# Mixture-of-experts weight ring: where the loading queue waits for the previous expert's landing

### What does this kernel compute?

```python
def swiglu(x, w_gate, w_up, w_down):
    return (jax.nn.silu(x @ w_gate) * (x @ w_up)) @ w_down

def moe(u, ...):                       # u [1056, 1024], top 8 of 64 experts per token
    ...
    # tokens sorted by expert, each expert's list padded to blocks of 128
    xb = u_pad[buf_t].reshape(NB, 128, 1024)
    def expert_block(args):
        xblk, e = args
        return swiglu(xblk, exp_w_gate[e], exp_w_up[e], exp_w_down[e])   # 1024x256, 1024x256, 256x1024, f32
    yb = lax.map(expert_block, (xb, block_e)).reshape(NB * 128, 1024) * buf_w[:, None]
    routed = jnp.zeros_like(u_pad).at[buf_t].add(yb)[:T]
    return routed + swiglu(u, sh_w_gate, sh_w_up, sh_w_down)
```

### What was edited?

SyncE's order within one expert's reload is altered. Before, SyncE waited for the landing of expert e - 1 and counted it ready ahead of every part of expert e. Now it reads the block count, waits for `up_done` of e - 4, issues gate and up of e, then waits for the landing of e - 1 and counts it, then waits for `down_done` of e - 4 and issues down of e. With 64 experts and four slots the second loop, which is taken out, ran zero times.

```diff
-            def reload(e, s, blocks_before):
+            def reload(e, s, blocks_before, loads_before):
                 wait_before_addressed(sp, up_done, blocks_before, sp_passed)
                 load_part(k, sp, e, s, 0)
                 load_part(k, sp, e, s, 1)
+                sp.wait_ge(weights_loaded[(s - 1) % NW], loads_before * 48)
+                sp.sem_inc(weights_ready, 1)
                 wait_before_addressed(sp, down_done, blocks_before, sp_passed)
                 load_part(k, sp, e, s, 2)
...
             with sp.Fori(0, (E_N - NW) // NW) as i:
                 for s in range(NW):
-                    sp.wait_ge(weights_loaded[(s - 1) % NW], (i + (1 if s == 0 else 2)) * 48)
-                    sp.sem_inc(weights_ready, 1)
                     before = sp.value_load(k.end_tab[0:1, bass.ds(i * NW + s, 1)], min_val=1, max_val=NBLK)
-                    reload(i * NW + (NW + s), s, before)
-            for e in range(NW + (E_N - NW) // NW * NW, E_N):
-                sp.wait_ge(weights_loaded[(e - 1) % NW], ((e - 1) // NW + 1) * 48)
-                sp.sem_inc(weights_ready, 1)
-                before = sp.value_load(k.end_tab[0:1, e - NW:e - NW + 1], min_val=1, max_val=NBLK)
-                reload(e, e % NW, before)
+                    reload(i * NW + (NW + s), s, before, i + (1 if s == 0 else 2))
```

### What did one profiled run look like?

The page is one execution under the profiler, slowest core; times in us unless marked ns, Lnnn a source line. Parts: engine busy times, 40 slices in busy tenths (PEclk is TensorE's granted clock), DMA queues, the critical chain, the costliest instruction groups (busy, mean ns, idle before and its releaser), DMA issues. The chain is left out here.

```text
span 2873.5 us, 31350 instructions
## 1 busy us (share of the span) xinstructions
PE 2733.5 (95%) x10346; PEld 1615.7 (56%) x10347; DVE 1058.7 (37%) x1633; ACT 572.4 (20%) x1076; POOL 827.1 (29%) x996
## 2 busy tenths in 40 slices
PE   7997999997999899999999898999999999999996
PEld 4564888864676556666666566444444444444443
DVE  3333333334657578832111373322222222222224
ACT  3213333324434200011000130111111111111112
POOL 1000222112434000000000012665655555565553
PEclk8998999998999999999999999999999999999998
DMA  6621000021010111211201220788877888888874
GB/s 241 230 95 25 16 16 23 16 56 44 23 44 23 42 33 33 74 33 48 80 22 64 89 105 3 282 275 272 244 234 209 269 282 292 288 258 267 292 242 138
DMA packets 162802, 382.19 MB, mean 133 GB/s; under 512 B 24595, under 2 KB 111711, under 8 KB 134793
## 3 DMA queue, kind: packets, MB, share of 16 engines
q1 hardware_dynamic: 130449, 311.52, 30.4%
q0 software_dynamic: 32256, 69.33, 10.6%
HBM read 339.65 MB, written 72.94 MB: 144 GB/s over the span
## 5 line engine op out<-in xcount | busy, mean ns | idle before, releaser
L2567 PE MATMUL ps<-big 128*128 x1536 | 678.3, 595 | 5.5 <-SPq L2494 4.7
L2567 PEld LDWEIGHTS ps<-big 128*128 128x128 f32 x1536 | 286.1, 191 | 328.9 <-issue 328.9
L2519 POOL DMA_INDIRECT big<-u_rows,big x384 | 393.2, 1024 | 170.0 <-issue 84.9
L1760 PE MATMUL ps<-big 128*128 128x352 f32 x1152 | 346.8, 461 | 5.7 <-SPq L1696 5.7
L2577 PE MATMUL ps<-big 128*128 x768 | 345.4, 593 | 0.8 <-ACT big L2631 0.8
L2672 DVE SCALAR_TENSOR_TENSOR big<-big,ps 128x256 f32<-128x256 f32 x96 | 64.0, 667 | 652.6 <-ACT big L2621 652.4
L1760 PEld LDWEIGHTS ps<-big 128*128 128x128 f32 x1152 | 220.3, 191 | 128.5 <-SPq L1696 6.1
L2577 PEld LDWEIGHTS ps<-big 128*128 128x128 f32 x768 | 146.2, 190 | 183.9 <-issue 183.9
L849 PE MATMUL ps<-big 128*128 128x352 f32 x576 | 205.8, 464 | 2.0 <-DMA big<-in_w_in 1.9
L2535 POOL DMA_INDIRECT y_rows<-big x96 | 155.8, 1623 | 146.8 <-issue 82.0
L1304 PE MATMUL ps<-big 128*128 128x352 f32 x576 | 185.4, 470 | 10.2 <-DVE big L1524 7.5
(11 more groups left out here) (554 smaller groups left out, 2991.8 us busy)
## 6 DMA issues: line engine op xcount, KB each, us to landing
big<-in_exp_w_gate SPq DMA_DIRECT2D x64, 1024.0 KB
big<-in_exp_w_up SPq DMA_DIRECT2D x64, 1024.0 KB
big<-in_exp_w_down SPq DMA_DIRECT2D x64, 1024.0 KB
big<-in_ada_w SPq DMA_DIRECT2D x24, 1024.0 KB, 8.0
big<-in_w_in SPq DMA_DIRECT2D x48, 512.0 KB, 4.1
big<-in_w_in SPq DMA_DIRECT2D x6, 1024.0 KB, 5.3
big<-in_w_branch SPq DMA_DIRECT2D x24, 256.0 KB, 4.5
big<-u_rows,big POOLq DMA_INDIRECT x384, 5.6
```

Of the source, the lines that this page charges most:

```text
L1760: ins = pe.matmul(ps[:, c, 0:CW], ring_g[:, q % 2, j, :], k.hT[:, j, c * CW:(c + 1) * CW], start=(j == 0), stop=(j == KT - 1))
L2519: g.indirect_dma_start(out=x_rows[:, u, x * 256:(x + 1) * 256], out_offset=None, in_=u_quarters, in_offset=bass.IndirectOffsetOnAxis(idx_i ...
L2567: ins = pe.matmul(ps[:, 2 + u, :].rearrange("p (g f) -> p g f", f=FF), xT[:, u, j, :], gate_up[:, j], start=(j == 0), stop=(j == KT - 1))
```

### How fast was the old version?

| what | value |
| --- | --- |
| time, median of 3 runs | 2877.73 us (2874.3 to 2880.58) |
| the profiled execution's span | 2873.5 us |
| TensorE busy | 2733.5 us (95%) |
| GpSimd busy | 827.1 us (29%) |
| VectorE busy | 1058.7 us (37%) |
| HBM read, written | 339.65 MB, 72.94 MB |
| gate/up matmuls (L2567) | 1536 of 595 ns mean: 678.3 us |
| down matmuls (L2577) | 768 of 593 ns mean: 345.4 us |

### Faster or slower?

Run time stayed within half a per cent, down by 0.31%.

The changed kernel takes 2868.59 us (median of 6 runs, 2867.45 to 2872.99) against 2878.68 us for the kernel before (6 runs, 2873.28 to 2881.42). The ratio is 0.9969, with a 95% interval of 0.9955 to 0.9982: 5.2 to 13.0 us faster, clear of noise, and inside the range that was forecast.

A forecast was written before the change was run, and what follows sets the result against it. The prediction took TensorE, about 10.5 us a block, to set the pace in the experts' stretch. Its gain was 4.68 + 3.03 = 7.7 us (0.27%); it expected 2869.5 us, between 2863 and 2878.

The forecast's parts named there:

- TensorE sets the pace, and all else that the change frees is off the path: Experts' stretch: TensorE needs about 10.5 us a block; what the change frees elsewhere is off the path, TensorE being busy.
- the queue drains between two experts when gate of e waits for the landing of e - 1: One-block experts: SyncE issues e only once e - 1 has landed, 12 us apart or more, so the ring runs dry.
- the load of one expert into its slot, a reload, would become 1 to 2 us shorter: Half dozen short experts ahead of 2323 us: 1 to 2 us per reload, together more than the missing 4.68 us.
- the sum: TensorE's path in the experts' stretch: wait of 4.68 us plus 3.03 us of aftermath, 7.7 us or 0.27% gained.
- the slowed group behind the wait counts with it: The 16 matmuls after TensorE's wait took 10.06 us, 3.03 more than the usual 7.03, and this is gained too.
- counting the previous expert's landing later, after the wait for the next slot, costs nothing: SyncE counts e - 1 after waiting for up of e - 4; TensorE needs it two experts later, so no cost.
- The way to a slower kernel, denser loads that hold up the accumulating stores: Store cycles passing 10.5 us by 0.5 us over 40 blocks: near 2890 us; slower by over 0.2% had chance 0.10.

### Why was the prediction right, and the step that was mis-sized?

**Main cause.** The kernel became faster because one wait of TensorE for expert weights went away, 4.68 us long, and with it the slow clock behind it: the 16 matmuls after the wait took 10.06 us in place of 7.03 us. Together that is 7.71 us; the experts' stretch went from 1022.19 to 1014.41 us, 7.78 us less. The timed runs put the change at 5.2 to 13.0 us (ratio 0.9955 to 0.9982). With the new order only where experts 24 to 35 are loaded into their slots, the 12 loads around the wait, the stretch took 1014.65 us; with the new order everywhere but there, a wait of 2.04 us stood in the same place and the kernel came out at 0.9990 of the time before (0.9980 to 1.0000). These two runs show where the cost sat; its size differs from one execution to the next.

**That TensorE sets the pace, and all else that the change frees is off the path: right.** SyncE waited 544.4 us for landings before and 154.7 us after, 390 us less, and the kernel gained about 8 us. A block takes TensorE 10.52 us in both kernels.

**That the queue drains between two experts when gate of e waits for the landing of e - 1: right.** In the kernel before, the DMA engines moved nothing from 2328.5 to 2330.0 us, between two experts' loads; in the kernel after they were 1.00 to 1.02 busy from 2320 to 2340 us. To end the pause altogether was not needed: with the block count read and the slot waited for ahead of the landing, but nothing issued early, the engines still moved nothing for 0.5 us, and the wait was gone all the same (2870.51 us, ratio 0.9979).

**That the load of one expert into its slot, a reload, would become 1 to 2 us shorter: the step that was mis-sized.** Over experts 28 to 33 a reload came every 14.21 us before and every 10.47 us after, 3.74 us less, and it stops there because TensorE, at 10.52 us a block, releases no slot sooner. The prediction worked its 1 to 2 us out from no row. The DMA engines stood still for 1.5 us, but ran thin on both sides of it: from 2326 to 2332 us they moved 140 GB/s on average, against 362 GB/s in the kernel after from 2330 to 2340 us, which comes to some 3.7 us of lost transfer, an estimate from these two figures (6 us times 1 - 140/362). The prediction also did not name SyncE's own work between landing and issue, which is a part of that gap: the block count was read there (0.6 us with its address steps), and that read now stands ahead of the wait. Moving the read and the wait for the slot ahead, with nothing issued early, brought the period to 12.82 us. Reading the count twice in the old order made the kernel slower by 0.26%, with four waits of 9.42 us in all; reading it twice in the new order cost nothing (0.9971). The mistake did not touch the sum, since the sum was bounded by the wait and not by the loads.

**That the slowed group behind the wait counts with it: right.** In the stretch behind the wait the granted clock was 0.50, the lower of the two levels, 1.2 GHz, and back at 1.00 from 2336 us on. The Trainium skill, "TensorE: Matmul & The Clock Gate", section "HAM oscillation — how this bites in real kernels", tells of a matmul kernel in which matmuls that waited for a DMA start again at the lower clock. The trace agrees for the wait of 4.68 us. Not every wait brought it: behind the one of 2.04 us, 16 matmuls took 7.13 us.

**That counting the previous expert's landing later, after the wait for the next slot, costs nothing: right.** No wait of TensorE for weights is left in the kernel after.

**The way to a slower kernel, denser loads that hold up the accumulating stores: did not come.** GpSimd's wait for stores went from 137.9 to 138.3 us, ScalarE's from 25.1 to 29.3 us, and neither reached TensorE.

**What stays open.** The forecast time of 2869.5 us is not quite its own sum: 2877.73 - 7.7 is 2870.0 us, and no term gives the other 0.5 us. That the sum came so near is in part luck: it took the wait of one execution for all of them, and with the old order only in the 12 loads around it, the wait in that trace was 2.04 us, with no slowed group behind it. The medians lie 10.1 us apart and the trace accounts for 7.8 us. The rest is within the interval; runs of one and the same kernel spread by 5 to 18 us, and routing, ahead of the experts, differed by 5.6 us between the two profiled executions. How long the wait was in the other runs of the kernel before, no trace shows.

### What carries over to other kernels?

A loader that waits for one transfer's landing before it issues the next leaves the DMA queue empty for its whole path, register reads and address steps included (1.5 us at zero here, with 0.95 us from landing to issue); put one more transfer in the queue ahead of that wait, and read what can be read before it. What that is worth is not the loader's waiting time (390 us less here) but the one wait where the ring of weight slots ran dry and the slow clock behind it (7.7 us). A wait that is the small remainder of a race between loads and matmuls can be removed in several ways: with both parts issued ahead the kernel took 2868.59 us, with one part 2871.81 us, with none but the reads and waits moved 2870.51 us. That one way works does not show that it was needed.

### What was not expected of the hardware?

- The price of a wait of TensorE was not its length: 16 matmuls took 7.13 us behind waits of 0.78, 1.79 and 2.04 us, 8.82 us behind 3.07 and 3.78 us, and 10.06 us behind 4.68 us, where an undisturbed group takes 7.03 us.
- The same idle time had different aftermaths in two executions: behind 3.26 us, 16 routing matmuls took 3.80 us before and 6.62 us after.
- A register read by SyncE took 0.27 us (median of 14, one of them 0.90 us). The Trainium skill, "DMA: Bandwidth & Descriptors", section "Latency and other measured facts", has a floor of about 600 ns for such a load; here the load alone took less than half of that, the whole read with its address steps 0.6 us, and the measurement decides.
